# The second residual and the down biases enter the sums at other places

**Profiler page.** One profiled execution on the slowest core, in us unless ns is written; L12 is line 12 of the kernel. 1 busy time (PEld: TensorE's weight loads), 2 busy tenths in 40 slices (PEclk: granted clock), 3 DMA queues, 4 the chain that ended last, 5 costly groups with the idle time before them and its releaser, 6 DMA issues.

```text
span 1297.6 us, 18880 instructions
## 1 busy us (share of the span) xinstructions
PE 1199.6 (92%) x8213; PEld 674.1 (52%) x8213; DVE 338.1 (26%) x615; ACT 145.1 (11%) x263; POOL 55.8 (4%) x121
## 2 busy tenths in 40 slices
PE   3999999999999999998989898969999999999896
PEld 2887668777545544454444343435444455443432
DVE  1263533438521212121111111111222122121112
ACT  0241310012110010000000000000000000000002
POOL 5000120111000000000000000000000000000000
PEclk9999999999999999999999999999999999999998
DMA  9934353549869999999999999999999999999994
GB/s 340 325 116 173 115 210 132 196 166 376 359 270 426 427 425 426 423 424 425 425 426 426 426 426 425 425 422 423 407 425 424 425 426 425 427 424 426 425 425 171
DMA packets 65702, 467.43 MB, mean 360 GB/s; under 512 B 4230, under 2 KB 6208, under 8 KB 32836
## 3 DMA queue, kind: packets, MB, share of 16 engines
q1 hardware_dynamic: 64324, 461.83, 86.8%
q0 software_dynamic: 1280, 4.21, 1.1%
HBM read 464.96 MB, written 1.06 MB: 359 GB/s over the span
## 4 chain that ended last, share of the span: by engine, by line
PE 70%; DMA 24%; DVE 2%; ACT 2%; issue 1%; SPq 0%; POOL 0%; DVEq 0%; POOLq 0%
PE PS L1550 24%; DMA ring<-in_exp_w_up 22%; PE PS L1602 13%; PE PS L1255 11%; PE PS L1523 5%; PE PS L1531 3%; PE PS L1475 2%; DMA ring<-in_w_ada 2%; PE PS L1402 1%; PE PS L1595 1%; PE PS L1200 1%; PE PS L1252 1%; PE PS L1462 1%; ACT PR_t L694 1%; PE PS L1391 1%
## 5 line engine op out<-in xcount | busy, mean ns | idle before, releaser
L1550 PE MATMUL PS<-ring,GAB_t 128*64 128x256 f32 (+1 forms) x2720 | 435.2, 467 | 29.9 <-DMA ring<-in_exp_w_up 25.3
L1550 PEld LDWEIGHTS PS<-ring,GAB_t 128*64 128x64 f32 x2720 | 200.9, 138 | 230.4 <-issue 147.2
L1602 PE MATMUL PS<-ring,PR_t 128*64 128x512 f32 x848 | 192.1, 594 | 11.9 <-ACT PR_t L694 11.9
L1255 PE MATMUL PS<-hT_t,ring 128*128 128x256 f32 x608 | 137.9, 383 | 0.6 <-DVE hT_t L791 0.6
L1255 PEld LDWEIGHTS PS<-hT_t,ring 128*128 128x128 f32 x608 | 113.4, 190 | 18.8 <-issue 2.5
L1602 PEld LDWEIGHTS PS<-ring,PR_t 128*64 128x64 f32 x848 | 62.1, 136 | 107.0 <-issue 100.8
L1118 DVE TENSOR_SCALAR PR_t<-PS 128x256 f32<-128x256 f32 x64 | 27.2, 425 | 242.6 <-PE PS L1552 242.6
L1109 DVE TENSOR_SCALAR PR_t<-PS 128x512 f32<-128x512 f32 x32 | 22.1, 692 | 251.3 <-PE PS L1552 251.3
L1046 DVE TENSOR_TENSOR PR_t<-PS,GAB_t 64x512 f32<-64x512 f32 x32 | 21.9, 684 | 208.9 <-PE PS L1602 208.9
L1523 PEld LDWEIGHTS PS<-QK_t,hT_t 128*128 128x128 f32 x512 | 59.8, 195 | 19.3 <-issue 18.8
L1523 PE MATMUL PS<-QK_t,hT_t 128*128 128x128 f32 x512 | 63.0, 282 | 6.7 <-issue 6.4
(11 more groups left out here) (309 smaller groups left out, 830.1 us busy)
## 6 DMA issues: line engine op xcount, KB each, us to landing
ring<-in_exp_w_gate SPq DMA_DIRECT2D x64, 2048.0 KB, 32.6
ring<-in_exp_w_down SPq DMA_DIRECT2D x53, 2048.0 KB, 31.6
ring<-in_exp_w_up SPq DMA_DIRECT2D x53, 2048.0 KB, 31.4
ring<-in_w_ada SPq DMA_DIRECT2D x12, 2048.0 KB, 9.0
extra_half<-in_exp_w_up SPq DMA_DIRECT2D x11, 2048.0 KB, 35.6
extra_half<-in_exp_w_down SPq DMA_DIRECT2D x11, 2048.0 KB, 27.1
ring<-in_w_in SPq DMA_DIRECT2D x10, 2048.0 KB, 14.4
ring<-in_w_out SPq DMA_DIRECT2D x2, 2048.0 KB, 11.4
```

The source lines that it names most:

```text
L1255: last = M.matmul(PS[:, 4 + i % 4, 0:T], w[:, k, c0:c0 + P], x[:, k, :], start=(k == 0), stop=(k == k_all - 1))
L1550: last = M.matmul(o, x[:, s, :], quarters(chunk(mat, s))[:, js, h, :], start=(s == 0), stop=False, tile_position=(0, 64 * h))
L1602: last = M.matmul(PS[64 * h:64 * h + 64, 3, :], hidT[:, q, 64 * f:64 * f + 64], chunk(mat, 4 * (q // 2) + 2 * f + q % 2)[:, 512 * h:512 * ...
```

**Starting point.**

| what | before |
|---|---|
| median of 3 runs | 1299.77 us (1298.74 to 1300.13) |
| the profiled execution's own time | 1299.34 us |
| its span | 1297.6 us |
| PE (TensorE matmul) busy | 1199.6 us, 92% |
| DVE (VectorE) / ACT (ScalarE) / POOL busy | 338.1 / 145.1 / 55.8 us |
| moved by DMA | 467.43 MB, mean 360 GB/s |
| DMA in slices of 32.4 us, the 9th to the 16th | 166, 376, 359, 270, 426, 427, 425, 426 GB/s |
| issue to landing, halves of the gate weights | 32.6 us (median) |

**Reference program.**

```python
def moe_ffn(h, router_w, router_b, w_gate, b_gate, w_up, b_up, w_down, b_down):
    logits = (h @ router_w + router_b)
    top_v, top_i = lax.top_k(logits, 4)
    top_w = softmax(top_v)
    comb = sum(one_hot(top_i, 32) * top_w[..., None], axis=-2)
    y = 0
    for e in range(32):
        gt = minimum(h @ w_gate[e] + b_gate[e], 7.0)
        up = clip(h @ w_up[e] + b_up[e], -7.0, 7.0)
        hid = (up + 1) * gt * sigmoid(1.702 * gt)
        y = y + comb[..., e:e + 1] * (hid @ w_down[e] + b_down[e])
    return y

x = x + gate1 * mixed
h2 = rms_norm(x, norm2_g) * (1 + scale2) + shift2
x = x + gate2 * moe_ffn(h2, ...)
out = rms_norm(x, normf_g)
```

**Change tried.** The second `begin_sum` takes the place of six small products while the experts are chosen. The down biases, multiplied by gate2, get a place of their own (`down_bias`, partitions 96 to 127 of a part of PR_t), and the transposed combining weights of all experts get a tile of their own (`combT_t`). The product of the two is added to the sums at expert 12. For the first pair nothing is combined, and the clears of OUTe and PWT are gone.

```diff
+BIAS_AT = 12
...
+        combT_t = sb("combT_t", 256)
...
+        down_bias, combT = PR_t[96:128, 2056:3080], combT_t[96:128, :]
...
ScalarE, expert(e):
-                if e == 0:
-                    act.wait_ge(sem["combT_full"], 1)
-                    nc.scalar.activation(PWT[0:NE, 1, :], PS[0:NE, 3, 0:T], ACT.Copy).then_inc(sem["combT_ready"], 1)
                 act.wait_ge(sem["t1_ready"], e + 1)
                 nc.scalar.activation(sg, t1, ACT.Sigmoid, scale=ALPHA).then_inc(sem["sg_ready"], 1)
+                if e == BIAS_AT:
+                    act.wait_ge(sem["combT_full"], 1)
+                    nc.scalar.activation(combT, PS[0:NE, 3, 0:T], ACT.Copy).then_inc(sem["combT_ready"], 1)
...
VectorE, ahead of the experts:
-            link(V.memset(OUTe, 0.0))
             dve.wait_ge(sem["bias_loaded"], 16 * 8)
-            V.tensor_tensor(OUTe[0:NE, :], bdown, gate2r, ALU.mult).then_inc(sem["prologue"], 1)
+            V.tensor_tensor(down_bias, bdown, gate2r, ALU.mult).then_inc(sem["prologue"], 1)
...
-            link(V.memset(PWT[:, 1, :], 0.0))
...
TensorE, while the experts are chosen:
-            keep_warm(6, 1)
+            begin_sum(1)
             pe.wait_ge(sem["chosen_ready"], 1)
...
TensorE, expert(e):
                 if k == 0:
                     pe.wait_ge(sem["out_read"], 2 * p + 1)
-                    if p == 0:
-                        begin_sum(1)
+                    if p:
+                        combine(PWT[:, 1 - pp], OUTe, "combined")
+                    if e == BIAS_AT:
                         pe.wait_ge(sem["comb_ready"], 1)
                         for a in range(TT):
                             last = M.transpose(PS[0:NE, 3, P * a:P * a + P], COMB[:, a, 0:NE], ident)
                         last.then_inc(sem["combT_full"], 1)
                         pe.wait_ge(sem["combT_ready"], 1)
-                    combine(PWT[:, 1 - pp], OUTe, "combined")
+                        for a in range(TT):
+                            for h in range(2):
+                                M.matmul(PS[:, 4 + 2 * a + h, :], combT[:, P * a:P * a + P], down_bias[:, 512 * h:512 * h + 512],
+                                         start=False, stop=True, skip_group_check=True)
                     pe.wait_ge(sem["weighted_ready"], p + 1)
                     transpose_weights(PW[:, pp], 3).then_inc(sem["pt_full"], 1)
```

**After the run.** Run time stayed within half a per cent, down by 0.19%.

| what | before | after |
|---|---|---|
| median of 20 runs | 1300.10 us (1297.19 to 1304.44) | 1297.49 us (1295.28 to 1302.10) |
| ratio, 95% interval | | 0.9981 (0.9973 to 0.9990) |
| the profiled execution's own time | 1299.34 us | 1298.97 us |
| its span | 1297.6 us | 1297.2 us |

The kernel became 0.19% faster, 2.6 us, where 5.7 us were forecast.

The account below looks back on a forecast made before the run. Where the change acts, the prediction took the kernel to pass from a stage bound by TensorE to one bound by the weight transfers. Sum: 1299.8 - 5.7 = 1294.1 us, range 1292.7 to 1297 us.

Parts of the forecast that it names:

- 5.7 us were forecast: First expert: the whole gap in the weight stream closes, and the kernel gets about 5.7 us faster.
- the end is set by when the stream of weights becomes continuous: From the second expert on, nearly every slice shows about 425 GB/s, so the stream's becoming continuous sets the end.
- the 6.2 us of sums, transposes and bias products of the first expert: TensorE work after the first expert's gate product: about 6.2 us before its next work; without it, issue at about 371.2 us.
- a hole in the stream: After 418 us, three 2 us stretches at 45, 8 and 70 GB/s: 5.5 us of lost transfer against 425 GB/s.
- `begin_sum` in place of the small products: Second begin_sum, 1.98 us with its overlap, replaces warming matmuls ahead of the wait for the choice; costs at worst a few tenths.
- The additions of the biases at expert 12: About 5 us with the wait for ScalarE, falling where TensorE waits for weights in each pair; costs little.
- The rival of the forecast: Expert 12: burst with few transfers queued stops the stream 5 us and more; with worse-timed instruction fetch 1303 us; slower 0.03.
- every later weight arrives that much earlier: After the first expert's gap closes, all later weights come about 5.7 us earlier.
- a delay of TensorE hidden as long as transfers are queued: Inside the continuous stream, TensorE delays cost nothing while transfers are queued, which take some 32 us from issue to landing.

**Why the prediction was right in the first expert and wrong at the further turn.**

**What was right.** The forecast said that the end is set by when the stream of weights becomes continuous, and that the 6.2 us of sums, transposes and bias products of the first expert delayed one load and left a hole in the stream. After the change that load is issued at 370.62 us instead of 377.39 us, and the stretch 361 to 384 us carries 384 instead of 272 GB/s, which is 6.1 us of stream, 0.6 us of it because this execution came to the stretch earlier, where 5.7 us were forecast. Shortly ahead of the further turn the weights come 5.5 us earlier (TensorE stops waiting for the same half at 846.20 instead of 851.68 us). With the further turn of expert 18 taken out of both kernels, the change is worth 4.8 us (1296.24 to 1291.45 us), most of the forecast, and the last up weights come 5.0 us earlier (1261.80 instead of 1266.83 us).

**What else held.** `begin_sum` in place of the small products cost nothing: the count of the chosen tokens began at 351.62 us instead of 352.25 us, by the 0.63 us that TensorE was already ahead some 7 us earlier. The additions of the biases at expert 12 cost nothing either: TensorE is busy for 58.4 of the 60 us around them, and the stream goes on at 425 GB/s. The rival of the forecast had a stream that stops at these additions, which didn't come, and instructions fetched at a worse moment, which did come, by the reading below, but at expert 18. Its 1303 us were not worked out from rows.

**The step that failed** is that "every later weight arrives that much earlier" up to the end. The forecast had a delay of TensorE hidden as long as transfers are queued, and took for granted, without a reason, that the queue outlasts every such delay and that the change leaves each as long as it was. Neither holds at expert 18, where the engines branch to a second copy of the code for its tokens beyond 64. That turn costs the kernel before 3.4 us (1299.68 to 1296.24 us without it) and the changed kernel 5.6 us by the medians (2.6 us below the kernel before with the turn, 8.2 us without), so some 2.2 us of the gain are given back there, with more than 2 us of spread to each side. The traces give the direction: in the one profiled execution of each, the turn put off the last weights by 1.6 us before the change and by 8.6 us after it. In the changed kernel's, 860 to 950 us carry 376 GB/s instead of 417, 8.7 us of stream, because TensorE waits 4.53 us on the way back, by all signs for its instructions, where it had not waited, and runs the next gate product in 9.84 us instead of 7.09 us at the lower clock. That execution is no typical one: it lies 1.5 us above the median although it saved 1.7 us behind the last weights. An estimate from these three numbers for the turn in the median execution is 8.6 - 1.5 - 1.7 = 5.4 us, near the 5.6 us of the medians.

**Main cause of the measured outcome.** The change closes a hole of about 5 us in the stream of weights (4.8 us by time without the turn, 4.9 and 5.5 us by when the weights came), and a further turn that became dearer takes about half of it back, which leaves 2.6 us. The first half of this is shown by times and traces; the second by the traces, with times that agree in direction. What made the turn dearer is, by the traces and not by the times, where the code lies, which the diff moved by adding and taking away instructions ahead of the turn. Taking 24 instructions out of the kernel before, far ahead of the experts, cost 5.4 us, 3.5 us of it in the turn by the medians and 3.0 us by the traces (4.6 instead of 1.6 us), without any change of the experts' work. Putting the code of the changed kernel back into its old places brought back the waits of the kernel before almost to the number (5.78 and 0.86 us for 5.74 and 0.65 us, none on the way back), raised the stretch from 376 to 413 GB/s and made the turn as cheap as before, 1.8 us instead of 8.6 us. The Trainium skill (Runtime: NRT & Kernel Launch, Instruction fetch mechanics) has a branch out of the pages held wait for a fetch; the waits of 5.4 to 6.8 us on the way in, in all five traces with the turn, agree. On the way back one trace has a wait and four have none.

**What stays open.** That last kernel, with its code back in the old places, took 1296.4 us, 3.5 us below the kernel before, so by the medians only about 1 us of the 2.2 us came back, with an interval of 1.4 us to each side, while its profiled execution had all of it back. Whether the rest is noise, or a cost of the turn that doesn't hang on the place of TensorE's code, wasn't settled; the code of the other engines was not put back in every place. Nor is it known what in the place of the code decides: the kernel before with 24 instructions fewer has the way back, counted in instructions, where the changed kernel has it, and didn't wait there. The 1.9 us that these 24 fewer cost outside the turn by the medians may be chance: in the traces without the turn the weights come 1.7 us later ahead of its place (852.27 for 850.55 us), in those with it only 0.1 us (851.80 for 851.68 us).

**The range.** 1292.7 to 1297.0 us missed 1297.49 us by half a microsecond, and the measured 0.19% lies just inside the 0.2% for which only a chance of 0.07 was given. The trace of the kernel before did show the place: 5.74 us of "issue" at 871 us, and slices of 407 GB/s beside 425. The forecast doesn't mention them, and its sum has no term for the further turn.

**What to carry to other kernels.**

In a kernel bound by its stream of weights, look for the holes at the start of the stream: 6 us of work of TensorE there were worth 4.8 us, while some 4.6 us of it (the biases, with their transposes and the wait for ScalarE, 697.89 to 702.44 us) cost nothing in the middle of the stream. Then look for every other place where the stream dips, and ask whether the change can move what makes it dip: a branch to code far away is such a place, and instructions added or taken away ahead of it can change what it costs by as much as such a change brings (24 fewer made it 3.0 us dearer in the traces). When two kernels differ by 2 us, a comparison with the branch taken out of both tells the work from the place of the code, and the time between two waits for the same weights tells it within one trace to some tenths of a microsecond.

**What the runs showed of the hardware that had not been expected.**

- 24 instructions of TensorE fewer, far from where they matter, made a kernel of 1300 us 5.4 us slower; the first wait for instructions at one and the same branch was 5.35 to 6.83 us in the five traces that have it, with a second one of 0.65 to 2.57 us in three of them, and at the branch back it was 4.53 us in one trace and none in four.
- Behind these waits TensorE ran at a lower clock: 0.50 to 0.52 for at least 2 us behind the first wait on the way in, in all five traces. In the changed kernel the granted clock was 0.81 in 925:930 and 0.51 in 930:935, behind a wait of 4.53 us, and a gate product took 9.84 us instead of 7.09 us.
- Behind a wait of 2.5 to 2.9 us for weights the lower clock comes in some traces and not in others. In the trace of the kernel before it comes behind the last up weights (0.66 in 1270:1275, a group of 16 products in 2.79 us), in the changed kernel it doesn't (1.00, 1.95 us), and in the traces of eight kernels the same group took 1.95 us twice and 2.79 to 3.68 us six times. The 20 runs spread over 7 us in both kernels, and one profiled execution is too little for a difference of 2 us.
